# Old states in four column groups of the array, k v row halves in turn, q k products in the masked blocks only

### What is the reference?

```python
def step(s, inp):
    qc, kc, vc, gc = inp
    b = jnp.cumsum(gc, axis=1)
    b_ref = b[:, C // 2:C // 2 + 1]
    a = jnp.einsum('bihd,bjhd->bhij', qc * jnp.exp(b - b_ref), kc * jnp.exp(b_ref - b))
    a = jnp.where(mask, a, 0.0)
    o = (jnp.einsum('bhij,bjhv->bihv', a, vc)
         + jnp.einsum('bihd,bhdv->bihv', qc * jnp.exp(b), s))
    b_last = b[:, -1]
    s = (jnp.exp(b_last)[..., None] * s
         + jnp.einsum('bjhd,bjhv->bhdv', kc * jnp.exp(b_last[:, None] - b), vc))
    return s, o
```

### What was edited?

The old states of a sample group of four are now multiplied with 32 rows of q as weights, each sample in its own group of 32 columns of the array, all 256 state columns moving; the result goes into a bank of its own (`os`). ScalarE copies it into `old_out`. At the end of each attention bank two products with rows of the identity (`own_rows`) add the right 8 rows of each sample to the output. The four k v products go through the two row halves in turn. The q k products are made in 64x64 blocks only, and VectorE copies the blocks of four heads in one instruction.

```diff
-               [("o", h, 0), ("o", h, 1), ("g", 2 * h), ("kv", h, 0), ("kv", h, 1), ("g", 2 * h + 1)]
+               [("os", h), ("g", 2 * h), ("kv", h, 0), ("kv", h, 1), ("g", 2 * h + 1), ("o", h, 0), ("o", h, 1)]
...
+        old_out = sq[:, :, 0:2 * 128].rearrange("p v (g n) -> p v g n", g=2)
+        own_rows = ar[:, CONST:CONST + 160].rearrange("p (j k) -> p j k", k=40)[:, :, 0:8]
...
-                    last = mm(o[0:n, h * n:(h + 1) * n], ke[:, h, t0:t0 + n], qe[:, h, t0:t0 + n], start=True, stop=True)
+                    for p0 in range(0, n, C):
+                        at = h * n + p0
+                        last = mm(o[p0:p0 + C, at:at + C], ke[:, h, t0 + p0:t0 + p0 + C], qe[:, h, t0 + p0:t0 + p0 + C],
+                                  start=True, stop=True)
...
-                outs = [claim(("o", h, vc)) for vc in range(2)]
                 pe.wait_ge(ss_in[h], 16)
-
-                def old_states(vc):
-                    def one(b):
-
-                        s0 = NP + b * L
-                        mm(outs[vc][:, s0:s0 + L], ss_st[h % 2][:, b, vc * 128:(vc + 1) * 128],
-                           q[:, h, s0:s0 + L], start=b == 0, stop=False, skip_group_check=True)
-                    return one
-                weights_times("g", 2 * h, xt, between=old_states(0))
+                o = claim(("os", h))
+                for g in range(2):
+                    for j in range(4):
+                        last = mm(o[32 * j:32 * j + 32, g * DV:(g + 1) * DV], q[:, h, NP + 32 * g:NP + 32 * g + 32],
+                                  ss_st[h % 2][:, 4 * g + j, :], start=True, stop=True)
+                last.then_inc(full(("os", h))[0], 1)
+                weights_times("g", 2 * h, xt)
                 if h == 0:
                     pe.wait_ge(klt_ready, 3)
                     pe.wait_ge(v_ready, 1)
-                for half in range(2):
-                    o = claim(("kv", h, half))
-                    for c2 in range(2):
+                pair = [claim(("kv", h, half)) for half in range(2)]
+                for c2 in range(2):
+                    for half in range(2):
                         p0 = half * C
-                        last = mm(o[:, c2 * DV:(c2 + 1) * DV], klt[p0:p0 + C, c2, h * 128:(h + 1) * 128],
+                        last = mm(pair[half][:, c2 * DV:(c2 + 1) * DV], klt[p0:p0 + C, c2, h * 128:(h + 1) * 128],
                                   v[p0:p0 + C, c2, h * DV:(h + 1) * DV], start=True, stop=True)
-                    last.then_inc(full(("kv", h, half))[0], 1)
-                weights_times("g", 2 * h + 1, xt, between=old_states(1))
+                        if c2 == 1:
+                            last.then_inc(full(("kv", h, half))[0], 1)
+                weights_times("g", 2 * h + 1, xt)
                 if h == 0:
                     pe.wait_ge(at_ready, 3)
                 pe.wait_ge(sp_ready, 4 * (h + 1))
+                pe.wait_ge(old_ready, h + 1)
                 for vc in range(2):
-                    o = outs[vc]
+                    o = claim(("o", h, vc))
                     f0 = h * DV + vc * 128
                     for t, (t0, n) in enumerate(TILES):
                         mm(o[:, t0:t0 + n], v[0:n, t, f0:f0 + 128], at_[0:n, t, h * n:(h + 1) * n],
-                           start=False, stop=False, skip_group_check=True)
+                           start=t == 0, stop=False, skip_group_check=True)
                     for c in range(1, NP // C):
-                        last = mm(o[:, c * C:(c + 1) * C], sp_st[:, h % 2, c - 1, vc * 128:(vc + 1) * 128],
-                                  q[:, h, c * C:(c + 1) * C], start=False, stop=c == NP // C - 1,
-                                  skip_group_check=True)
+                        mm(o[:, c * C:(c + 1) * C], sp_st[:, h % 2, c - 1, vc * 128:(vc + 1) * 128],
+                           q[:, h, c * C:(c + 1) * C], start=False, stop=False, skip_group_check=True)
+                    for g in range(2):
+                        s0 = NP + 32 * g
+                        last = mm(o[:, s0:s0 + 32], old_out[:, vc, g, :], own_rows,
+                                  start=False, stop=g == 1, skip_group_check=True)
                     last.then_inc(full(("o", h, vc))[0], 1)
...
+                act.wait_ge(*full(("os", h)))
+                if h:
+                    act.wait_ge(*full(("rms", h - 1)))
+                A(old_out, bank(("os", h))[:, :].rearrange("p (g v n) -> p v g n", g=2, v=2), ACT.Copy).then_inc(old_ready, 1)
+                act.wait_ge(old_ready, h + 1)
+                act.sem_inc(freed(("os", h)), 1)
...
-                for h in range(HEADS):
-                    last = V.copy_predicated(at_[0:n, t, h * n:(h + 1) * n], m, bank(("a", t))[0:n, h * n:(h + 1) * n])
+                for p0 in range(0, n, C):
+                    rows = slice(p0, p0 + C)
+                    dst, src = [x.rearrange("p (h i) -> p h i", h=HEADS)[:, :, p0:p0 + C]
+                                for x in (at_[rows, t, 0:HEADS * n], bank(("a", t))[rows, 0:HEADS * n])]
+                    last = V.copy_predicated(dst, m[rows, p0:p0 + C].unsqueeze(1).broadcast_to([C, HEADS, C]), src)
```

More of the change, by code:

```diff
@@ L395, in build @@
         sq_ready = sem("sq_ready")
+        old_ready = sem("old_ready")
         ot_ready = sem("ot_ready")
@@ L775, in split, with weights_times @@
                 pe.wait_ge(split_ready, 2 * n + half)
-            def weights_times(kind, i, rhs, chunks=KC, per_unit=2, between=None):
+            def weights_times(kind, i, rhs, chunks=KC, per_unit=2):
                 n = UNIT_NO[(kind, i // per_unit)]
@@ L784, in weights_times @@
                 for c in range(chunks):
-                    if between is not None:
-                        between(c)
                     for a, b in THREE:
```

### What does the profiler show before the change?

One profiled execution on the slowest core, in us unless ns is written; L12 is line 12 of the kernel. 1 busy time (PEld: TensorE's weight loads), 2 busy tenths in 40 slices (PEclk: granted clock), 3 DMA queues, 4 the chain that ended last, 5 costly groups with the idle time before them and its releaser, 6 DMA issues.

```text
span 1241.7 us, 15101 instructions
## 1 busy us (share of the span) xinstructions
PE 1164.8 (94%) x6229; PEld 641.6 (52%) x6229; DVE 468.8 (38%) x811; ACT 253.6 (20%) x420; POOL 30.0 (2%) x48
## 2 busy tenths in 40 slices
PE   8999999999999998998998979989988989999995
PEld 7999999988444432443343324333433443343332
DVE  4676665665723231323131323222231322332235
ACT  4643434411201111111110111011101110110113
POOL 0000010200000000000000000000000000000001
PEclk9999999999999998999998989999998998999998
DMA  9635544781799999999999999999999999999994
GB/s 371 260 107 208 182 148 155 258 356 68 287 428 413 408 430 429 431 429 433 431 433 432 430 436 429 433 430 433 431 433 432 430 435 430 433 430 426 428 426 191
DMA packets 27242, 453.50 MB, mean 365 GB/s; under 512 B 3341, under 2 KB 3469, under 8 KB 8248
## 3 DMA queue, kind: packets, MB, share of 16 engines
q1 hardware_dynamic: 17424, 271.75, 52.9%
q10 hardware_dynamic: 5840, 167.91, 31.4%
q0 software_dynamic: 3936, 13.25, 3.2%
HBM read 446.70 MB, written 6.31 MB: 365 GB/s over the span
## 4 chain that ended last, share of the span: by engine, by line
PE 66%; DMA 26%; DVE 4%; ACT 1%; issue 1%; SPq 0%; DVEq 0%; ACTq 0%
PE bank L1161 26%; DMA ring<-in_w_gu 20%; PE bank L1187 12%; PE bank L788 12%; PE bank L1211 3%; DMA arena<-in_w_gu 3%; DMA ring<-in_w_last 3%; PE bank L1134 2%; PE bank L845 2%; PE bank L878 1%; DMA arena<-in_w_gk 1%; PE bank L937 1%; PE bank L924 1%; PE bank L1144 1%; PE bank L857 1%
## 5 line engine op out<-in xcount | busy, mean ns | idle before, releaser
L1161 PE MATMUL bank<-ring,arena 128*64 128x512 f32 x1504 | 344.5, 613 | 38.3 <-DMA ring<-in_w_gu 38.3
L1161 PEld LDWEIGHTS bank<-ring,arena 128*64 128x64 f32 x1504 | 111.2, 141 | 248.8 <-issue 218.7
L788 PE MATMUL bank<-arena_r,ring_r 128*128 128x320 f32 x832 | 179.2, 316 | 1.4 <-DVE ring_r L1750 1.4
L1187 PE MATMUL bank<-ring,arena 128*64 128x512 f32 x752 | 171.2, 597 | 0.0
L2162 DVE SCALAR_TENSOR_TENSOR arena_r<-bank,arena,arena_r 64x512 fp32r<-64x512 f32 x62 | 46.5, 750 | 273.2 <-ACT arena_r L1620 272.7
L1161 PE MATMUL bank<-arena 128*64 128x512 f32 x544 | 127.4, 622 | 15.6 <-DMA arena<-in_w_gu 15.6
L788 PEld LDWEIGHTS bank<-arena_r,ring_r 128*128 128x128 f32 x832 | 136.1, 188 | 2.7 <-DVE ring_r L1750 1.6
L2127 DVE COPY arena<-bank 128x512 f32<-128x512 f32 x32 | 22.1, 692 | 275.8 <-PE bank L1161 275.8
L1608 ACT ACTIVATE arena<-bank 128x512 f32<-128x512 f32 x32 | 19.1, 598 | 419.5 <-PE bank L1161 419.5
L1187 PEld LDWEIGHTS bank<-ring,arena 128*64 128x64 f32 x752 | 50.5, 136 | 92.8 <-issue 89.9
L1161 PEld LDWEIGHTS bank<-arena 128*64 128x64 f32 x544 | 38.8, 143 | 93.2 <-issue 76.1
(11 more groups left out here) (309 smaller groups left out, 965.4 us busy)
## 6 DMA issues: line engine op xcount, KB each, us to landing
ring<-in_w_gu SPq DMA_DIRECT2D x24, 4096.0 KB, 23.5
ring<-in_w_down ACTq DMA_DIRECT2D x15, 4096.0 KB, 24.2
ring<-in_w_gu ACTq DMA_DIRECT2D x15, 4096.0 KB, 32.5
ring<-in_w_gu SPq DMA_DIRECT2D x16, 2048.0 KB, 13.5
ring<-in_w_mix SPq DMA_DIRECT2D x31, 1024.0 KB, 5.2
arena<-in_w_gu SPq DMA_DIRECT2D x7, 4096.0 KB, 23.4
ring<-in_w_down SPq DMA_DIRECT2D x11, 2048.0 KB, 28.8
arena<-in_w_gu SPq DMA_DIRECT2D x10, 2048.0 KB, 11.9
```

What stands on the lines that cost most here:

```text
L788: last = mm(o[:, 0:NT], w[a][:, c, f0:f0 + 128], rhs[b][:, c, :], start=c == 0 and a + b == 0, stop=c == chunks - 1 and a == 1)
L1161: last = mm(ex[i][side * CAP:(side + 1) * CAP, :], xgt[:, 2 * j + c, block * CAP:(block + 1) * CAP], w[:, c, i * D + side * 512:i * D + (s ...
L1187: last = mm(ex[4][side * CAP:(side + 1) * CAP, :], actt[:, 4 * j + c, :], w[:, c, side * 512:(side + 1) * 512], start=j == 0 and c == 0, s ...
```

### How fast was the old version?

| what | before |
|---|---|
| median of three runs | 1243.22 us (1243.13 to 1243.66) |
| span of the profiled execution | 1241.7 us |
| granted TensorE clock, mean | 0.975 |
| TensorE busy | 1164.8 us (94%) |
| VectorE busy | 468.8 us (38%) |
| ScalarE busy | 253.6 us (20%) |
| TensorE, VectorE, ScalarE busy from 127.0 to 140.3 us | 13.13, 10.49, 6.83 us |

### Faster or slower?

Change in run time: +1.3%.

The changed kernel takes 1260.01 us (median of four runs, 1259.04 to 1261.27) against 1243.44 us for the kernel before (four runs too, hence not quite the median of three above): a ratio of 1.0132, 95% interval 1.0120 to 1.0144. It is slower by 16.6 us. In the comparisons further down, one disturbed execution of ten of the kernel with the filled wait and one of 25 of the kernel before are left out. The profiled execution has a span of 1259.4 us against 1241.7 us, and a mean granted clock of 0.960 against 0.975.

A forecast was written before the change was run, and what follows sets the result against it. The prediction took VectorE's chain to set the end where the change acts; +3.2 us for three heads and about -0.5 us for head 0 made +2.7 us, so 1245.9 us, range 1242.4 to 1248.6.

The forecast's parts named there:

- Where the change acts, VectorE sets the end: Heads 1 to 3: VectorE's unbroken run, from 130.52 us to the attention products at 140.27 us, sets the end, not TensorE.
- The new copy on ScalarE: ScalarE's copy of the old outputs falls into VectorE's reciprocal and costs nothing.
- TensorE will only wait longer there: Heads 1 to 3, stretch covered by VectorE: fewer old-state records only lengthen TensorE's wait, by some 2.5 to 3 us.
- The rival that the prediction named: VectorE's chain gives way as TensorE delivers sooner; four heads give about 1236.5 us; faster by over 0.2%: chance 0.13.
- The length of that wait: TensorE's wait in heads 1 to 3 grows by some 2.5 to 3 us: 4.6 us a head removed, at most 1.8 added.
- Four new products a head on the path: Behind the wait, identity-row products, 8 records a head, cost 1.08 us a head; three heads +3.2 us.
- Head 0 gives back about 0.5 us: Head 0 has room before its attention products: 1.4 to 1.8 us back, less 1.1 us added, about -0.5 us.
- The shift comes through whole: Later stages start when the mixer ends, so the whole shift of +2.7 us reaches the end time.

### Why was the prediction wrong?

**The main cause.** The change made the kernel 16.6 us slower (1260.01 against 1243.44 us) because it took work from TensorE in a place where TensorE had to wait for VectorE anyway. In heads 1 to 3 the wait grew from at most 0.2 us to 2.5 us, and between 0.2 us ahead of the end of each such wait and 1.3 us behind it TensorE's granted clock fell to half (0.50), for 10.2 to 13.7 us. That costs 15.5 us of the 16.8 us by which the stage behind the heads starts later. With products of 2.6 us, whose result is thrown away, put in the place of the wait, the changed kernel took 1244.55 us, 1.0002 times the kernel before, at a clock of 1.00 in every head. The kernel before with only the old states' products left out, and nothing added, took 1253.53 us against 1244.13 us.

**"Where the change acts, VectorE sets the end": right for heads 1 to 3.** From the end of ga to the next attention product it is 13.1 us before and after. With 1.6 us of VectorE's work moved out of that chain it was 11.6 us. The new copy on ScalarE costs nothing, as forecast: it runs from 136.98 to 137.58 us in head 2, inside VectorE's reciprocal (136.26 to 138.41 us).

**"TensorE will only wait longer there", at no cost: this step failed.** The prediction counted the products behind the wait at the prices of the kernel before. The stretch from the first attention product to the end of ga went from 12.6 us to 19.55, 18.13 and 18.08 us, where 13.43 us is its price at full clock. The sum had no term for the clock at all; it was missing 15.5 us, and the range (up to 1248.6 us) made no room for it. The rival that the prediction named lay on the faster side, with VectorE's chain giving way in every head; in head 2 that chain took 9.75 us before and after.

**The length of that wait: nearly right (2.5 to 3 us forecast, 2.5 us measured), but by luck.** It was worked out as 4.6 us a head of old products less at most 1.8 us of new ones. Both were too large, by 1.2 and 0.8 us, and the errors nearly cancel. The 4.6 us are busy time that overlaps the g products: in head 0 these took 10.8 us with the old states between them and 7.5 us without, so 3.4 us went. The new 16 records took 1.0 us. That leaves 2.4 us.

**Four new products a head on the path: right, a little too dear.** 1.08 us a head were forecast for the products with identity rows; at full clock they took 0.84 us (0.42 us for each four records). Three heads: 2.5 us instead of 3.2 us.

**Head 0 gives back about 0.5 us: right in sign, too small.** Counted from the first q k product to the end of ga it took 26.32 us instead of 28.04 us, so it gave 1.7 us; with the wait filled it was 26.33 us. Of this 0.85 us are the q k products, which were taken as up to 0.4 us dearer in 40 short records and took 1.54 us instead of 2.39 us. Another 2.0 us lie between there and the attention products, 1.1 us were lost behind them. The prediction let VectorE's recurrence end where it had ended before, and so capped the gain; it ended 12.8 us after the first q k product instead of 14.0 us, with VectorE idle for 0.9 us instead of 1.8 us on the way. The end of ga itself came 1.2 us earlier in the profiled execution and 2.0 us earlier with the wait filled; that difference was already there when the q k products started (73.90 and 73.07 us, 73.39 us before). The q k blocks and the k v turns alone, made in the kernel before, gave 1243.66 against 1244.13 us, no difference clear of the noise.

**The shift comes through whole: right.** 16.8 us at the start of the stage behind the heads, 16.9 us at the first expert, 16.6 us in the measured times.

### What carries over to other kernels?

Work taken from TensorE ahead of a wait that another engine ends is not merely worth nothing: the longer wait can cost the clock of what follows. So when a change shortens TensorE's side of such a meeting, shorten the other engine's chain by as much in the same step, or leave (or put) work in the gap, and in the forecast price what follows the wait at half clock too. Filling the gap brought the changed kernel back to the time of the kernel before (1244.55 us), and so did moving 1.6 us out of VectorE's chain (1243.12 us, with a wait of 1.0 us left, behind which the clock still fell in two heads of three in its profiled run); neither made it faster than it had been. When a kernel gets slower with less work in it, read the granted clock stretch by stretch before looking for a costly instruction.

### What did the runs show of the hardware that was not expected?

- The clock came back long after the work did: with waits of 2.5 us it was at half for 13.7, 10.2 and 10.2 us, with TensorE busy but for the first 0.2 us of the first. Longer waits were no dearer: in the kernel with the old states left out, behind waits of 3.7 us, heads 1 to 3 lost 4.0 to 4.6 us each, against 4.7 to 6.1 us for the clock alone behind 2.5 us.
- The fall does not come with the end of the wait. In the changed kernel it came 0.2 us before it in head 1, and 1.3 and 0.7 us after it in heads 2 and 3; with VectorE's chain shortened, 2.5 and 1.7 us after it, with TensorE busy again at 1.00 in between.
- The length of the wait alone does not decide. With the old states left out, a wait of about 1.4 us in head 0 left the clock at 1.00; with VectorE's chain shortened, 1.0 us left it at 1.00 in head 1, and in heads 2 and 3 of the same execution the clock fell to half. What tells these apart stays open.
- With 128 rows and 256 moving columns, four column groups of 32 ran at 63 ns a record (1.00 us for 16 records), two groups of 64 at 111 ns (7.1 us for 64 records).
- Row halves in turn brought the k v products nothing: 4.6 and 4.5 us for 32 records.
